# Moving the operand buffers hB, xs, cs, vs and ones of a two-block transformer kernel within SBUF

### What does this kernel compute?

```python
# first block
mod = silu(c) @ w_ada + b_ada                      # shift, scale, gate
h = rms(x, norm_g) * (1 + scale) + shift
proj = h @ w_in                                    # 2048 -> 8192, split in eight
att = chunk_attention(q, k, v) * silu(a_z)
hg = hgrn2(g_q, g_f, g_i) * silu(g_z)
x = x + gate * (concat([att, hg]) @ w_out)
# second block
z = rms_norm(x, g_mix) @ w_in_2                    # 2048 -> 1856
x = x + concat([y_pool, y_mla, y_mem]) @ w_o_2
h = rms_norm(x, g_ffn)
g = h @ w_gate                                     # 2048 -> 5632
gc = conv3(g, conv_w) + conv_b
x = x + (silu(gc) * (h @ w_up)) @ w_down           # 5632 -> 2048
```

### What does the change do?

Only addresses in SBUF change. Behind `hA` and behind `hB` 64 bytes are left free and not 32; the step that brought `hB` to the same place in 2048 bytes as `hA` is gone; `vs` (small vectors, one value to a partition for each use) and `ones` move from between `hA` and `hB` to behind `cs`. `early` and `E1`, which lie over `hB`, and `hB2` move with it. The bytes of each buffer's start, counted from the start of `raw`, worked out from the shapes:

| buffer | before | after |
|---|---|---|
| raw, wh, wl, hA | 0, 32768, 49152, 65536 | the same |
| xs | 98336 | 98368 |
| hB | 116736 (57 x 2048) | 114752 (56 x 2048 + 64) |
| cs | 149536 | 147584 |
| vs | 114720 | 152960 |
| mk | 154912 | 154336 |
| wp | 155936 | 155360 |
| ones | 116096 | 157408 |
| cols | 157984 | 157920 |
| work | 158880 | 158816 |

No instruction is added, removed or put elsewhere, and no size changes.

```diff
         hA = sb("hA", [P, KT, 512], F32R)
-        at[0] += 32
+        at[0] += 64
         xs = sb("xs", [P, KT, T])
-        vs = sb("vs", [P, NVEC])
-        ones = sb("ones", [P, P])
-        at[0] += (hA_off - at[0]) % 2048
         early = nc.alloc_sbuf_tensor_at("early", [P, 4096], F32, offset=at[0] + 32)
         E1 = nc.alloc_sbuf_tensor_at("E1", [P, 512], F32, offset=at[0] + 32 + 15 * 2048)[:, :]
         hB_off = at[0]
         hB = sb("hB", [P, KT, 512], F32R)
-        at[0] += 32
+        at[0] += 64
         cs = sb("cs", [P, NCST])
+        vs = sb("vs", [P, NVEC])
         mk = sb("mk", [P, len(LEVELS), P], U8, 1)
         wp = sb("wp", [P, 4, P])
+        ones = sb("ones", [P, P])
         cols = sb("cols", [P, 224])
```

### What does the profiler show before the change?

How to read it: one execution, slowest core, us unless ns; L and a number is a source line. 1 busy time by engine, 2 the same in 40 slices (tenths; PEclk the granted TensorE clock), 3 DMA queues, 4 the chain that set the end, 5 groups by cost and what they waited for, 6 DMA issues and landing times.

```text
span 1627.2 us, 24289 instructions
## 1 busy us (share of the span) xinstructions
PE 1579.5 (97%) x9650; PEld 1404.5 (86%) x9650; DVE 1151.1 (71%) x1696; ACT 861.8 (53%) x1321; POOL 139.8 (9%) x164
## 2 busy tenths in 40 slices
PE   8999999988999999898999999999999999999999
PEld 6787889987999999886789888888888888888887
DVE  6888868877678976656677777777777777555544
ACT  6766446677655555454556554444444444444442
POOL 0000000312120320031414000000000000000000
PEclk9999999999999999999999999999999999999999
DMA  9999975513557864432234445555555545555552
GB/s 377 354 357 372 375 263 208 207 66 132 190 178 261 322 226 156 148 137 78 104 130 156 169 177 198 185 188 197 198 175 197 199 175 196 207 184 204 183 205 104
DMA packets 47825, 331.02 MB, mean 203 GB/s; under 512 B 5281, under 2 KB 6689, under 8 KB 8417
## 3 DMA queue, kind: packets, MB, share of 16 engines
q1 hardware_dynamic: 45184, 312.20, 52.4%
q0 software_dynamic: 2240, 17.04, 2.7%
q10 hardware_dynamic: 290, 0.25, 0.1%
HBM read 327.37 MB, written 2.10 MB: 202 GB/s over the span
## 4 chain that ended last, share of the span: by engine, by line
PE 71%; DVE 14%; ACT 6%; issue 3%; DMA 3%; POOL 2%; SPq 0%; ACTq 0%; DVEq 0%; POOLq 0%
PE ps L1142 19%; PE ps L1143 10%; PE ps L1138 6%; PE ps L1140 6%; PE ps L1139 6%; DVE wl L1886 5%; PE ps L1195 5%; PE ps L1197 5%; PE ps L1196 5%; DVE raw L1932 3%; ACT wh L1488 3%; DMA raw<-in_wts 2%; DMA xs<-in_xN 1%; PE ps L1185 1%; PE ps L1186 1%
## 5 line engine op out<-in xcount | busy, mean ns | idle before, releaser
L1886 DVE TENSOR_TENSOR wl<-raw,wh 128x1024 fp32r<-128x1024 f32 x512 | 624.0, 1232 | 346.9 <-ACT wh L1488 346.6
L1488 ACT ACTIVATE wh<-raw 128x1024 fp32r<-128x1024 f32 x512 | 531.4, 1055 | 357.3 <-PE ps L1197 130.5
L1142 PE MATMUL ps<-hA,wh 128*128 128x512 f32 x1408 | 488.7, 390 | 0.0
L1143 PE MATMUL ps<-hA,wl 128*128 128x256 f32 x1408 | 397.0, 282 | 0.0
L1142 PEld LDWEIGHTS ps<-hA,wh 128*128 128x128 f32 x1408 | 264.3, 188 | 55.3
L1143 PEld LDWEIGHTS ps<-hA,wl 128*128 128x128 f32 x1408 | 266.1, 189 | 0.0
L1138 PE MATMUL ps<-hA,wh 128*128 128x256 f32 x752 | 220.6, 293 | 0.0
L1139 PE MATMUL ps<-hA,wh 128*128 128x256 f32 x752 | 212.5, 283 | 0.0
L1140 PE MATMUL ps<-hA,wl 128*128 128x256 f32 x752 | 212.4, 282 | 0.0
L1138 PE MATMUL ps<-hB,wh 128*128 128x256 f32 x576 | 167.1, 290 | 5.7 <-issue 2.4
L1139 PE MATMUL ps<-hB,wh 128*128 128x256 f32 x576 | 162.9, 283 | 0.0
(11 more groups left out here) (287 smaller groups left out, 2065.2 us busy)
## 6 DMA issues: line engine op xcount, KB each, us to landing
raw<-in_wts SPq DMA_DIRECT2D x256, 1024.0 KB, 4.8
raw<-in_ada SPq DMA_DIRECT2D x36, 1024.0 KB, 5.6
side<-in_ada POOLq DMA_DIRECT2D x12, 1024.0 KB, 9.9
work<-in_memN SPq DMA_DIRECT2D x2, 1024.0 KB, 8.9
xs<-in_xN POOLq DMA_DIRECT2D x1, 2048.0 KB, 20.6
xs<-in_xT POOLq DMA_DIRECT2D x2, 1024.0 KB, 6.3
out_rows<-xs SPq DMA_DIRECT2D x8, 256.0 KB, 2.5
wp<-in_dt SPq DMA_DIRECT2D x8, 128.0 KB, 2.6
```

The source lines that it names most:

```text
L1142: e.matmul(ps[bank][:, :], w1, hl, start=first, stop=False)
L1143: i = e.matmul(ps[bank][:, T:2 * T], w2, hl[:, 0:T], start=False, stop=last)
L1488: e.activation(wh[:, h % WS, :], raw[:, n % RAW, part * HALF:(part + 1) * HALF], ACT.Copy).then_inc(s_hi)
L1886: e.tensor_tensor(wl[:, h % WS, :], src, wh[:, h % WS, :].bitcast(F32), ALU.subtract).then_inc(s_lo)
```

### What were the times without the change?

| what | value |
|---|---|
| median of three runs | 1628.98 us (1626.18 to 1631.18) |
| profiled execution, its own time | 1628.98 us |
| its span, first to last instruction | 1627.2 us |
| TensorE matmul busy | 1579.5 us, 97% |
| TensorE weight load busy | 1404.5 us, 86% |
| VectorE busy | 1151.1 us, 71% |
| ScalarE busy | 861.8 us, 53% |
| GpSimd busy | 139.8 us, 9% |
| mean granted TensorE clock | 0.991 of full speed |
| share of the chain that ended last | TensorE 71%, VectorE 14%, ScalarE 6%, issue 3%, DMA 3% |

### What was expected?

TensorE, busy for 97% of the span, was taken as the bound. 0 us from moving hB and up to 2 us saved on the xs load summed to 0 to -2 us: 1628 us, no change, range 1621 to 1634 us.

### Did it help?

The edit cost 0.65% of the run time.

The kernel became slower. In the first comparison, four runs of each, it took 1641.01 us (1639.46 to 1643.21) against 1629.38 us before: a ratio of 1.0065, with a 95% interval of 1.0047 to 1.0085. In a second comparison on another occasion, with more runs (11 of it, 16 of the kernel before), it took 1638.44 us against 1630.89 us, a ratio of 1.0041 (1.0025 to 1.0057). So the loss is some 8 us. The prediction of 1628 us, no change, with 1621 to 1634 us, missed it; the time came out near the 1641 us that it gave for a slower end.

The account below looks back on a forecast made before the run.

Parts of the forecast that it names:

- that durations hardly follow addresses on TensorE: TensorE products: 512 columns take 389 to 391 ns with either buffer, so moving hB by 64 bytes is worth 0 us.
- 282 and 283 ns for 256-column products: TensorE's 256-column products: 282 ns with hA, 283 ns with hB, read as durations hardly following addresses.
- The slower rival: Last stage: 1056 products rise from 389 to about 400 ns, adding 11 to 19 us, near 1641 us; chance 0.16.
- The gain of up to 2 us from xs: First load into xs, 20.55 us on the chain: a better start address could give a tenth, 2 us.
- The gate and up products of the feed-forward stage: Feed-forward stage: products reading the shifted hA2 take 390 ns for 512 columns, taken as a sign that addresses hardly matter.

### Why was the prediction wrong?

**The cause.** The change moved hB, the stationary operand of the last stage (w_down), to a place 64 bytes off the weights' in 2048 bytes. Each of that stage's 1056 products of 512 columns then starts 233.3 ns after the one before it and no longer 226.8 ns, and the stage takes 245.7 us from the first to the last start of one of its lines, where it took 238.8 us: 6.9 us, of the 7.6 us that the kernel lost in the comparison with 11 runs of it. Moving hB, with what lies over and behind it, and leaving xs, vs and ones in place made the kernel 8.2 us slower (ratio 1.0039, 1.0023 to 1.0054); the change with hB put back left it where it was (0.9996, 0.9983 to 1.0010). Moving hA, hB and the weights together by 64 bytes cost nothing (0.9996, 0.9980 to 1.0012), so it is the distance between the operands. With TensorE alone at work, a stationary tile 64 bytes off the weights' place started a product every 233.3 ns, one at the same place every 227.0 ns.

**The step that failed: that durations hardly follow addresses on TensorE, so that moving hB by 64 bytes against hA and the weights is worth 0 us.** The move was worth 6.9 us in the last stage. The prediction took its 0 from rows with equal durations: 390 ns with hA2, which stands 32 bytes off the weights' place, and 389 to 391 ns with hA and hB. These rows don't ask the question. In the products with hA2 the weights are the stationary operand and the activations move; in the other rows the activations are stationary, but both buffers stood at distance 0 from the weights. No row that it used had a stationary activation tile at another place than the weights. One set of rows of the kernel before did, in products of the same shape as the last stage's: the eight products of each of three lines with hB2, then 32 bytes off, as the stationary operand. This is the first of the three lines of before:

```profile
L1161 PE MATMUL ps<-wh,hB x8: 392/396/628, 691.7 to 765.7; 128*128 128x512 f32 x8
```

Its median is 396 ns, and 389 in the last stage: the loss of a product could be read there, on products too few to show in the time. The page prints hB and hB2 under one name, since they lie over one another, so the place has to be taken from the code.

**The averages hid the rest.** The prediction also took 282 and 283 ns for 256-column products, over both uses of either buffer, as a sign that addresses don't matter. These means mix two groups. Within them the median distance from start to start is 120 ns for hA at distance 0 and 117 for hA2 and hB2 at 32, in the kernel before: addresses showed there, too.

**The slower rival was named, with the right stage and cause, and a price from the wrong row.** The prediction gave hB's lost alignment with the weights a chance of 16%, and 11 to 19 us for the last stage's 1056 products, from a group of 64 products of the opening with a mean of 407 ns. Those 64 had hB at the weights' place, too, and the mean is that high by a few long ones (their median is 389 ns, the longest 628). On the 1629 us before, 11 to 19 us end at 1641 to 1648 us; the sentence took the lower end alone. The measured price is 6.5 ns a product. That the total came out near the 1641 us of that sentence is luck: 1641.01 us in the first comparison was 11.6 us above before, and the second one, with more runs, has 1638.44 us, 7.6 us above.

**The gain of up to 2 us from xs did not come.** The load of xN landed after 18.0 us and not 20.6. It landed after 20.1 us with xs at its new place and hB back, and after 18.5 us with xs at the old place and hB moved: this is the scatter of one 2 MB load, and doesn't follow the address.

**What was right.** The gate and up products of the feed-forward stage, with hA2, kept their pace: 579 products of that stage in 100 us, before and after. The moves of xs, cs, vs and ones add nothing that shows: with hB put back and these four at other places than before, the kernel lost nothing (0.9996, 0.9983 to 1.0010).

**Two smaller costs of hB's buffer.** hB2, the second name of the same buffer, went from 32 to 96 bytes off. That slowed the 1728 narrow products of 256 columns that read it as the moving operand, from 117 to 120 ns from start to start, some 5 us if each had counted. The stretch that holds them was only 1 to 2.5 us longer: 381.7 to 382.8 us from the first to the last start in four profiles with hB2 at 32 bytes, 383.8 to 384.2 us in three with 96; what took up the rest is not shown. That is too little to show in the time: with hB2 put back to 32 bytes off and hB left, the kernel stayed at a ratio of 1.0051 (1.0033 to 1.0069). The 192 products of the opening with hB stationary went from 389 to 394 ns in the median, yet their stretch did not grow: 53.8 us before from the first to the last start, 51.8 us after.

**What stays open.** How TensorE loses the time isn't seen in a record. The weight loads take 188 ns in both kernels, and each lies beside the product before it, so the load of a stationary tile and the stream of moving columns read SBUF at the same time; that they get in each other's way is argued from the distance, not shown. The Trainium skill, page "SBUF — State Buffer", section "A bandwidth-pool intuition that's wrong (but worth ruling out)", gives TensorE a second, independent read port for weight loads. No run here shows the ports themselves. In these runs the time still depends on the two operands' places: with TensorE alone at work, the tile's place against the moving operand's decides between 227.0 and 233.3 ns.

### What carries over to other kernels?

Where TensorE is the limit, loads a new stationary tile for each product and streams 512 float32r columns against it, give both operands' buffers one place in 256 bytes (of the distances tried, 0, 256, 512 and 1024 bytes cost nothing), and say so beside the allocation: here a line that only pads was worth 0.4% of the kernel. Before an address is called free, look for a row in the trace that has the same operand in the same role at another place, and compare medians and start-to-start times of that row, not the mean of a group that the profile's names have put together.

### What did the runs show of the hardware that was not expected?

With the roles exchanged, weights stationary and 256 activation columns moving, a distance of 0 is no longer best. TensorE alone, one line of each three, by the moving tile's place less the weights':

```profile
L97 PE MATMUL ps<-zero,wl x64: 283/283/283, 626.9 to 649.6; 128*128 128x256 f32 x64
...
L97 PE MATMUL ps<-thirtytwo,wl x64: 281/281/282, 649.9 to 672.2; 128*128 128x256 f32 x64
...
L97 PE MATMUL ps<-ninetysix,wl x64: 277/280/283, 695.2 to 717.8; 128*128 128x256 f32 x64
...
L97 PE MATMUL ps<-oneninetytwo,wl x64: 276/276/276, 740.9 to 762.4; 128*128 128x256 f32 x64
...
L97 PE MATMUL ps<-minussixtyfour,wl x64: 276/276/279, 831.8 to 853.2; 128*128 128x256 f32 x64
```

From start to start this is 120.1 ns at distance 0, 118.0 at 32, 119.6 at 96, 113.8 at 192 and 113.2 at 1984 (the lines' lengths over 189 products). So of the distances tried none is best for both patterns. At 192 and 1984 bytes, one place in 256, the narrow products had the shortest times of all that were tried; whether a whole kernel gains by it wasn't run.
